# Column sums over three sources, one chunk without a half product, and constant products in the gaps of the last chain

### Which function is being tuned?

```python
def rms_norm_2(x, g):
    xf = x.astype(jnp.float32)
    y = xf * lax.rsqrt(jnp.mean(xf * xf, axis=-1, keepdims=True) + EPS)
    return (y * g.astype(jnp.float32)).astype(x.dtype)

def second_block(x, mem, positions, ...):
    for l in range(2):
        h = x + 0.5 * swiglu(rms_norm_2(x, ffn1_norm[l]), ffn1_w1[l], ffn1_w3[l], ffn1_w2[l])
        n = rms_norm_2(h, mix_norm[l])
        ...
        h = h + y @ w_out[l]
        h = h + 0.5 * swiglu(rms_norm_2(h, ffn2_norm[l]), ffn2_w1[l], ffn2_w3[l], ffn2_w2[l])
        x = rms_norm_2(h, final_norm[l])
    return x
```

### What does the change do?

Behind the two attentions over the memory and the mixers (where x is finished in pairs of chunks), that is for `xat0`, `mlp0`, `xat1`, `mlp1`, `ffn2_0` and `ffn2_1`, GpSimd adds the squares of chunks 0 to 5, and TensorE's column sums take three sources (the sum, chunk 6, chunk 7) into the same bank. For `out`, the norm at the end, GpSimd adds chunks 0 to 6, and TensorE takes two sources. Chunk 7 of the last feed-forward's down product writes all three passes to one half of its bank; ScalarE's copy and VectorE's addition are gone for it. Five bfloat16 products of 512 columns with constants stand before and five behind the last column sums; their results are not read.

```diff
--- before.py
+++ after.py
@@ -215,6 +215,18 @@
 
 def width(u):
     return PARTIAL if u in NARROW else UNIT
+
+
+def chunks_left(f):
+
+    if f in ("xat0", "mlp0", "xat1", "mlp1") or f[:4] == "ffn2":
+        return (6, 7)
+    return (7,) if f == "out" else ()
+
+
+def in_one(f, oc):
+
+    return f == "ffn2_1" and oc == KC - 1
 
 
 def even_heads(b):
@@ -392,8 +404,17 @@
         last.then_inc(*mark("csum", name))
 
     def stream_sums(f, bank):
-        pe.wait_ge(*(at("sqsum_x0") if f == "x0" else at("sqsum", f, KC - 1)))
-        column_sums(f, b.acc(), bank)
+
+        rest = chunks_left(f)
+        pe.wait_ge(*(at("sqsum_x0") if f == "x0" else at("sqsum", f, KC - 1 - len(rest))))
+        if rest:
+            pe.wait_ge(*at("sq", f, KC - 1))
+        srcs = [b.acc()] + [b.sq(c) for c in rest]
+        for t in range(NT):
+            for n, src in enumerate(srcs):
+                last = pe.matmul(ps[:, bank, t:t + 1], src[:, t * P:t * P + P], b.c("ones")[:, 0:1], start=(n == 0),
+                                 stop=(n == len(srcs) - 1))
+        last.then_inc(*mark("csum", f))
 
     def memory_sums(tag, bank):
         pe.wait_ge(*at("sqsum_m", tag))
@@ -480,7 +501,10 @@
                     pe.wait_ge(*at("lo", v))
                 if oc == 0 and kc % 2 == 0:
                     pe.wait_ge(*at("hlo", f, kc // 2))
-                last = wide_tile(bank, v, at_tile % 16, b.hT, kc, kc == 0, kc == per_out - 1)
+                if in_one(f, oc):
+                    last = tile(ps[:, bank, 0:S], v, at_tile % 16, b.hT, kc, kc == 0, kc == per_out - 1)
+                else:
+                    last = wide_tile(bank, v, at_tile % 16, b.hT, kc, kc == 0, kc == per_out - 1)
                 at_tile += 1
                 if at_tile % 16 == 0:
                     last.then_inc(*mark("unit", v))
@@ -873,7 +897,14 @@
                 spread(f"conv{l}", 1)
         out_projection(u0 + L_WO, fb, ((0, 1), (2, 3), (4, 5), (6, 7)), chunk, before, (2, 3, 0, 1))
         feed_forward(fb, u0 + L_FFB, True, sums_in_6(fb), spread_in_6(fb), memory_2(1) if l == 0 else None)
+
+    def idle_products(n):
+
+        for _ in range(n):
+            pe.matmul(ps[:, 2, :], b.ident_b[:, :], b.neg_b[:, 1, :], start=True, stop=True)
+    idle_products(5)
     stream_sums("out", 0)
+    idle_products(5)
     spread("out", 0)
 
 
@@ -1039,10 +1070,11 @@
         for dn, oc in enumerate(down_ends(gated)):
             v = u + (2 * n if gated else n) + dn
             if oc is not None:
-                act.wait_ge(*out_ready(M, f, u, gated, oc))
-                if oc:
-                    act.wait_ge(*at("osum", f, oc - 1))
-                act.activation(b.ff[:, 0, :], ps[:, 4 + oc % 4, S:2 * S], ACT.Copy).then_inc(*mark("ohalf", f, oc))
+                if not in_one(f, oc):
+                    act.wait_ge(*out_ready(M, f, u, gated, oc))
+                    if oc:
+                        act.wait_ge(*at("osum", f, oc - 1))
+                    act.activation(b.ff[:, 0, :], ps[:, 4 + oc % 4, S:2 * S], ACT.Copy).then_inc(*mark("ohalf", f, oc))
                 if oc == KC - 1:
                     x_chunk(nxt, oc)
             highs(v + 3)
@@ -1619,10 +1651,15 @@
         for dn, oc in enumerate(down_ends(gated)):
             v = u + (2 * n if gated else n) + dn
             if oc is not None:
-                dve.wait_ge(*at("ohalf", f, oc))
-                dve.tensor_tensor(s, ps[:, 4 + oc % 4, 0:S], b.ff[:, 0, :], ALU.add).then_inc(*mark("osum", f, oc))
-                dve.wait_ge(*at("osum", f, oc))
-                dve.tensor_tensor(s, s, b.factor(), ALU.mult).then_inc(*mark("oscaled", f, oc))
+                if in_one(f, oc):
+                    dve.wait_ge(*out_ready(M, f, u, gated, oc))
+                    dve.wait_ge(*at("xadd", nxt, oc - 1))
+                    dve.tensor_tensor(s, ps[:, 4 + oc % 4, 0:S], b.factor(), ALU.mult).then_inc(*mark("oscaled", f, oc))
+                else:
+                    dve.wait_ge(*at("ohalf", f, oc))
+                    dve.tensor_tensor(s, ps[:, 4 + oc % 4, 0:S], b.ff[:, 0, :], ALU.add).then_inc(*mark("osum", f, oc))
+                    dve.wait_ge(*at("osum", f, oc))
+                    dve.tensor_tensor(s, s, b.factor(), ALU.mult).then_inc(*mark("oscaled", f, oc))
                 dve.wait_ge(*at("oscaled", f, oc))
                 xs = b.x[:, oc, :]
                 dve.scalar_tensor_tensor(xs, s, 0.5 if gated else 1.0, xs, ALU.mult, ALU.add).then_inc(*mark("xadd", nxt, oc))
@@ -2120,7 +2157,7 @@
 
     def square_sums(f, pairs):
 
-        for c in range(1, KC):
+        for c in range(1, KC - len(chunks_left(f))):
             pool.wait_ge(*at("sq", f, c | 1 if pairs else c))
             if c == 1 and not pairs:
                 pool.wait_ge(*at("sq", f, 0))
```

### Where does the old version spend its time?

One profiled execution on the slowest core, in us unless ns is written; L12 is line 12 of the kernel. 1 busy time (PEld: TensorE's weight loads), 2 busy tenths in 40 slices (PEclk: granted clock), 3 DMA queues, 4 the chain that ended last, 5 costly groups with the idle time before them and its releaser, 6 DMA issues.

```text
span 1704.8 us, 24182 instructions
## 1 busy us (share of the span) xinstructions
PE 1666.4 (98%) x10081; PEld 1477.1 (87%) x10084; DVE 1230.3 (72%) x1483; ACT 872.9 (51%) x1053; POOL 193.9 (11%) x174
## 2 busy tenths in 40 slices
PE   7999999999999999999999999999999999999997
PEld 6889988888999888888889898888888899888886
DVE  7985577675747777577767877778787668787764
ACT  6554445444544545455544554556555545465552
POOL 0401010011101001100012110003200022020002
PEclk9999999999999999999999999999999999999998
DMA  7443345555434555555564225555555653145551
GB/s 285 156 164 133 139 150 196 182 188 198 174 124 148 192 206 195 181 198 183 193 236 165 99 76 201 187 181 220 181 198 184 235 183 129 72 173 191 181 196 50
DMA packets 41725, 295.13 MB, mean 173 GB/s; under 512 B 4752, under 2 KB 5008, under 8 KB 7056
## 3 DMA queue, kind: packets, MB, share of 16 engines
q1 hardware_dynamic: 39456, 282.61, 46.1%
q10 hardware_dynamic: 2160, 10.98, 1.6%
HBM read 292.52 MB, written 1.05 MB: 172 GB/s over the span
## 4 chain that ended last, share of the span: by engine, by line
PE 86%; DVE 8%; ACT 2%; POOL 2%; issue 1%; DMA 0%; POOLq 0%; ACTq 0%; DVEq 0%
PE ps L302 37%; PE ps L301 19%; PE ps L299 4%; PE ps L290 3%; DVE w_lo L1429 3%; PE ps L292 3%; PE ps L291 3%; PE ps L335 2%; PE ps L337 2%; PE ps L336 2%; PE ps L300 2%; PE ps L787 2%; DVE xT L1437 1%; PE ps L771 1%; ACT w_hi L907 1%
## 5 line engine op out<-in xcount | busy, mean ns | idle before, releaser
L1429 DVE TENSOR_TENSOR w_lo<-raw,w_hi 128x2048 fp32r<-128x2048 f32 x268 | 614.7, 2296 | 212.9 <-ACT w_hi L907 208.7
L302 PE MATMUL ps<-xT,w_hi 128*128 128x512 f32 x1736 | 620.7, 397 | 0.0
L907 ACT ACTIVATE w_hi<-raw 128x2048 fp32r<-128x2048 f32 x268 | 510.1, 1904 | 198.0 <-PE ps L302 117.9
L301 PE MATMUL ps<-xT,w_lo 128*128 128x256 f32 x1736 | 485.3, 280 | 0.0
L302 PE MATMUL ps<-hT,w_hi 128*128 128x512 f32 x1168 | 412.7, 397 | 0.0
L302 PEld LDWEIGHTS ps<-xT,w_hi 128*128 128x128 f32 x1736 | 326.9, 188 | 67.7
L301 PEld LDWEIGHTS ps<-xT,w_lo 128*128 128x128 f32 x1736 | 328.5, 189 | 11.3
L301 PE MATMUL ps<-hT,w_lo 128*128 128x256 f32 x1168 | 327.3, 280 | 1.4 <-DVE hT L1614 1.4
L302 PEld LDWEIGHTS ps<-hT,w_hi 128*128 128x128 f32 x1168 | 219.3, 188 | 51.1
L301 PEld LDWEIGHTS ps<-hT,w_lo 128*128 128x128 f32 x1168 | 220.3, 189 | 4.7 <-DVE hT L1614 2.7
L2129 POOL TENSOR_TENSOR ff<-ff 128x256 f32<-128x256 f32 x77 | 102.5, 1331 | 971.9 <-ACT ff L937 668.1
(11 more groups left out here) (259 smaller groups left out, 1999.7 us busy)
## 6 DMA issues: line engine op xcount, KB each, us to landing
raw<-weights_dram SPq DMA_DIRECT2D x264, 1024.0 KB, 4.8
tmp<-tap_diagonals_dram ACTq DMA_DIRECT2D x2, 1984.0 KB, 11.1
raw<-weights_dram SPq DMA_DIRECT2D x4, 768.0 KB, 4.4
tmp<-mem_dram ACTq DMA_DIRECT2D x2, 1024.0 KB, 6.4
x<-x_in_dram SPq DMA_DIRECT2D x2, 512.0 KB, 5.6
raw<-weights_dram SPq DMA_DIRECT2D x2, 512.0 KB, 7.0
arena<-mem_dram ACTq DMA_DIRECT2D x1, 1024.0 KB, 8.5
arena<-pool_mat_dram ACTq DMA_DIRECT2D x1, 1024.0 KB, 4.7
```

The lines of the kernel that those rows point to most:

```text
L301: pe.matmul(ps[:, bank, 0:S], lo, src[:, k, 0, :], start=False, stop=False)
L302: return pe.matmul(ps[:, bank, :].rearrange("p (a n) -> p a n", a=2), hi, src[:, k, :, :], start=False, stop=last)
L907: act.activation(b.w_hi[:, s, 0:w], b.raw[:, s, 0:w], ACT.Copy).then_inc(*mark("hi", u))
L1429: dve.tensor_tensor(b.w_lo[:, s, 0:w], b.raw[:, s, 0:w], b.w_hi[:, s, 0:w].bitcast(F32), ALU.subtract).then_inc(*mark("lo", u))
```

### What were the times without the change?

| | |
|---|---|
| median of three runs | 1707.6 us (1704.69 to 1707.78) |
| the profiled execution, its own time | 1706.11 us |
| its span | 1704.8 us |
| TensorE busy | 1666.4 us (98%) |
| VectorE busy | 1230.3 us (72%) |
| ScalarE busy | 872.9 us (51%) |
| GpSimd busy | 193.9 us (11%) |

### What was expected?

The prediction took TensorE, busy 98% of the span, as the bound. Its terms, 6.1 - 3.2 - 2.25 = +0.65 us, took 1707.6 to about 1708.2 us, with a range of 1704.5 to 1711.0 us.

### What happened to the run time?

Run time stayed within half a per cent, down by 0.33%.

The change makes the kernel faster. The median of six runs is 1700.58 us (1699.79 to 1701.60) against 1707.22 us of six runs before; the ratio is 0.9967, with a 95% interval of 0.9957 to 0.9977. That is 6.6 us less, where +0.65 us was forecast. Measured once more on another chip the change took 5.5 us off (1700.44 against 1705.91 us).

What follows compares the result with a forecast made beforehand.

Steps and rivals of the forecast that it cites:

- The cost of the passes: At six norms, 8 more TensorE passes each at 0.128 us, all in the path: 6.1 us added.
- The waits for GpSimd, -3.2 us: In the body, two TensorE waits for GpSimd before column sums go, as two additions of 1.33 us each are dropped.
- The end, -2.25 us: At the kernel's end, an earlier VectorE step, GpSimd's last addition gone and a faster spread together save 2.25 us.
- the part of the constant products: At the end, ten constant products fill most of both gaps and should keep the clock at 1.00.
- the chain up to the column sums: At the end, VectorE's first step comes about 0.87 us sooner and GpSimd's last addition leaves, 0.78 us: 1.65 us.
- the spread: At the end, after the last column sums, its 1.22 us halves with the clock kept up: -0.6 us.
- The narrow passes of the last chunk: In the last down product, three narrow passes have as many columns as the wide form and cost nothing.
- The forecast for the body: At the six norms before the end, added passes (6.1 us) less the waits for GpSimd (3.2 us): +2.9 us.

### Why was the prediction wrong?

**The cost of the passes, "all in the path".** This is the step that failed. The prediction charged 1.02 us at each of six norms for 8 more passes of TensorE, 6.1 us, because TensorE is 98% busy. Only one norm, the one ahead of the second attention over the memory, had nothing to set against the price, and there it was 0.90 us: 0.112 us a pass, where the forecast had taken 0.128 us from TensorE's busy time. At three others (ahead of the first attention over the memory and of the two feed-forwards of the first block) TensorE had a wait of 1.23 to 1.33 us right behind the column sum, for VectorE's low part of the next weight unit. The trace of before had these three waits, 3.9 us in all, among TensorE's waits; the sum left them out. With GpSimd's additions still made, the longer column sums fill 2.7 us of the 3.9. With the additions gone as well, these three norms, charged 3.1 us, gained 1.7 us.

**What GpSimd's additions do to VectorE.** The prediction took them out of TensorE's waits only. They also slow VectorE: around the first feed-forward's norm its four subtractions of x took 2.65 us before and 2.14 us after, and the low parts of the two next units 5.03 and 4.48 us. At the three norms the first of these low parts was ready 1.67 to 1.78 us after the column sums began before, and 0.63 to 0.75 us after the change. The product behind the longer column sums starts at about 1.25 us, so with VectorE freed 0.5 to 0.6 us of the added passes was in the path at each of the three norms: at these places the freed VectorE brings the gain, and the passes are hidden only in part. No run has the additions gone and the column sums short, so this split is read from the traces. With GpSimd making the two additions again at the three norms, for nobody, and nothing else changed, 5.03 us and waits for the low part came back (0.33, 0.41 and 0.45 us), the three places in the trace lost 1.64 us and the median 1.2 us (1701.63 against 1700.44 us). GpSimd suffers too: one addition took 2.59 us beside the low part of a unit, where the same addition took 0.73 us at the end of the kernel. The Trainium skill, "SBUF — State Buffer", section "SBUF: two separate sides", says that a VectorE operation with two inputs in SBUF and a GpSimd operation that reads SBUF take one pair of ports in turn, each for its whole length. That two such operations delay each other is what this trace shows; which of them holds the ports at a time is not in it.

**The waits for GpSimd, -3.2 us.** Both waits of 1.60 us in the two layers of the second block went, as forecast. The norm at the second of them gained 1.02 us, more than the 0.6 us of the sum (1.60 - 1.02).

**The clock behind an empty wait.** Not in the sum for the body. In before's profile the wait of 1.60 us in the first layer was followed by 3.3 us at a granted clock of 0.51, with 13 products in a stretch that holds 20 at 1.00. That norm gained 1.42 us more than the same norm in the second layer, where the clock had stayed up. With nothing but constant products put into the two waits of the kernel before, the clock was 1.00 there in the profile and the median fell from 1706.22 to 1704.49 us. The prediction used this effect at the end of the kernel, where it gave 0.22 us in the trace, and not where the same empty wait stood in the body.

**The end, -2.25 us.** The shorter chain was right; the part of the constant products was not shown, and one size was off. The trace shows -1.78 us: the chain up to the column sums shrank by 1.58 us (1.65 forecast), the 8 passes took 1.02 us at the full clock as forecast, but the spread went from 1.22 us only to 1.00 us, since the clock fell during it (0.64 in its window). In three other executions with the same end it took 0.70 us, so that -0.5 us is to be had when the clock stays. The ten constant products, which were to keep the clock up, show no gain: without them the column sums also took 1.02 us at 1.00, and the kernel took 1700.22 us, 6.0 us under before. Nor is the low clock of before's last column sums there in each execution: with the end left as before and only the body changed, four passes behind the same wait of 3.10 us took 0.60 us at 1.00. The narrow passes of the last chunk, forecast at nothing, cost 0.14 us ahead of this stretch.

**The sum.** The forecast for the body was +2.9 us and the trace shows -4.3 us. Of these 7.2 us, 4.8 are the three norms with a wait for the low part (3.1 charged, 1.7 gained), 1.4 the clock, 0.9 the two norms where TensorE waited for GpSimd (0.6 forecast and 1.02 measured for each, twice), and 0.1 the price of the passes. The main cause of the gain is in the body, not at the end: at three norms TensorE's waits for the low part are gone, because VectorE, freed of GpSimd's last two additions beside it, makes it 1.0 to 1.1 us sooner and the longer column sums cover the rest; at two more the waits for GpSimd are gone, and with one of them a stretch at half the clock. With the column sums in the body changed alone the kernel took 1701.41 us, 4.8 us under before. The measured 1700.58 us lies under the range of 1704.5 to 1711.0 us for the same reason.

What stays open: how often each empty wait brings the clock down. Times of one kernel differ by steps of 1.5 us, and a profile shows one execution. Also, of the 0.4 us by which each of the two norms that waited for GpSimd gained more than forecast, 0.12 us is the lower price of the passes and about 0.1 us the column sum itself (before, behind the wait, it took 0.60 us where 0.50 us is usual); the other 0.2 us was not isolated.

### What carries over to other kernels?

"Busy 98%" doesn't price added work on the bounding engine: look at what that engine waits for next behind each place where the work is put, since a wait for another engine takes it in for nothing, up to the length that the wait still has after the change. When an engine is relieved of work, ask first what the engine beside it did more slowly meanwhile; here, at three norms where TensorE never waited for GpSimd's additions, they still cost it half a microsecond each through VectorE. And an empty wait of TensorE of 1.6 us can cost nearly its own length once more in clock; remove or fill it.

### What did the runs show of the hardware?

One empty wait of 1.60 us was followed by 3.3 us at a granted clock of 0.51, and an equal one in the same execution by none. A wait of 1.93 us early in the program was followed by a lowered clock in some kernels' profiles (a mean of 0.83 from 30 to 40 us with the full change run again) and not in others (1.00 in its first profile). The single times go with it: 13 runs of before on one chip lie at 1704.4 to 1704.6, 1705.9 to 1706.1 and 1707.5 to 1707.7 us, with a mean clock of 0.996, 0.995 and 0.994. A difference of one such step between two single profiles is no result.

An addition of 128x256 on GpSimd that met the low part of a unit on VectorE, in before:

```profile
1019.71 2.59 POOL L2129 TENSOR_TENSOR ff<-ff 128x256 f32<-128x256 f32 x1
```

and one that met no low part of a unit:

```profile
231.02 0.74 POOL L2129 TENSOR_TENSOR ff<-ff 128x256 f32<-128x256 f32 x1
```
